# An encoder layer on eight cores: moving the adaLN projection, the latent-attention weights and the rope tables to earlier stages

## The chip, the cores and the metric

The program runs on the 8 cores of one Trainium2 chip (trn2). The batch has 4 sequences of 2048 tokens; cores 2b and 2b+1 work on sequence b, each on 1024 tokens of its own, and both compute the keys and values of all 2048 tokens. No core waits for another. The metric is the device time of the slowest core, in microseconds. On each core PE is TensorE, DVE is VectorE, ACT is ScalarE, POOL is GpSimd and SP is SyncE; each takes its instructions strictly in program order. Transfers with a type conversion (f32 weights in HBM to bf16 in SBUF) are issued by POOL, the others by SP.

## The reference, cut to what matters

```
mod = silu(c) @ w_ada + b_ada                 # w_ada 2048 x 12288, one row c per sequence
shift_m, scale_m, gate_m, shift_f, scale_f, gate_f = split(mod, 6)
h = rmsnorm(x, g_norm_mix) * (1 + scale_m) + shift_m
dq, dk, dv, q_lat, kv_lat, k_pe = split(h @ w_in)          # w_in 2048 x 3904
# group A, 8 heads: rope on a quarter of q, k; two softmax maps; (p0 - lambda p1) @ v; rmsnorm * 0.8
# group B, 8 heads: q = rmsnorm(q_lat) @ w_q_b, kv = rmsnorm(kv_lat) @ w_kv_b, rope on 64 dims
#          of q and on k_pe; softmax((qn.kn + qr.kr) * 192^-0.5) @ v
x = x + gate_m * (concat(A, B) @ w_out)
h = rmsnorm(x, g_norm_ffn) * (1 + scale_f) + shift_f
x = x + gate_f * (square(relu(h @ w_ff1)) @ w_ff2)
return rmsnorm(x, g_final)
```

## The kernel before, in words

**Order of the work.** `Prog.op` and `Prog.dma` write the program by hand, one engine queue each, and put in front of an instruction the waits that its named resources ask for. A read waits for the last writer, a write also for the readers. `Prog.barrier` makes every engine wait for all work so far.

**Stage 0** loads the first 8 of the 24 tiles of w_ada (`ada_load`, `ada_compute`, lines 337 to 352). A tile is 2048 x 512: 4 MB read as f32, 2 MB written as bf16. Its `load_w_cols` (line 300) issues two halves of 256 columns on POOL into one of two slots. Both halves name the resources `fa` and `fb` as written, so POOL waits at the second half until the first has landed. A slot's first half can be issued once the matmuls of the tile that lay there are done. `ada_compute` makes 64 matmuls with one column (line 347), the first 32 on the first half, and DVE adds the bias into `modcols` (line 350). Eight tiles give shift_m and scale_m, then `a1` (line 359).

**Stage A**, in two passes (the other half's 1024 tokens, then the core's own). `make_hT` takes 8 tiles of 128 tokens: SP loads x (1 MB) into one of two buffers, ACT squares and sums (L381, L382), DVE scales to bf16 (L386), PE transposes 16 blocks (L395), and DVE and ACT move them to `hT` with scale and shift (L401, L405). After a barrier `rope_tables` (lines 416 to 434) makes cosine and sine tables: SP broadcasts the positions, a chain of some 20 DVE instructions, and two Sin activations on ACT (L434) for each block of 512 tokens. Then come the projections with w_in (L484, L562).

**Stage B**, differential attention: 16 units (8 heads, 2 blocks of 512 queries) through `attention_unit` (line 609). A unit has 16 steps kt. Step kt issues the scores QK(kt+1) (two matmuls, L646), one exp of 1024 columns on ACT (L620), eight matmuls AV(kt) (L628), and last the extra work registered for that step (`run_stages`). Two score buffers are used in turn, so PE's order is QK0, QK1, AV0, extra0, QK2, AV1, extra1, QK3, and so on. After step 15 DVE copies the accumulators away (L637), on which the next unit's AV(0) waits. The extra work is the finalisation of the previous unit (`s1` at step 1, `s2` with four ACT squares at 4, `s3` at 7 with a POOL power L365, `s4` with four transposes at 10), and one w_ada tile: `ada_load` at step 0, `ada_compute` at step 13. The 16 tiles 8 to 23 so go one to a unit. DVE runs ahead of ACT where its inputs are there, so `s3` takes place before PE is at step 7.

**Stage C**, latent attention. After a barrier POOL loads w_qb and w_kvb, SP the positions, and two rope tables are made on DVE and ACT (`rope_tables`, lines 719 and following). Then PE makes Q, its rotary part, K and V from the latents (L723, L730), DVE and ACT in turn empty the accumulators (L458, L456), and 8 units of `attention_unit` follow.

**Stage D**: output projection (L856) and the feed-forward part (L875, L893), in two blocks of 512 tokens, with weights streamed by POOL.

## Time and profile before

| what | value |
|---|---|
| median of 2 runs | 2877.76 us (2862.9 and 2892.62) |
| the profiled execution | 2855.62 us; its span 2854.6 us on the slowest core |
| spans of the 8 cores | 2837.7 to 2854.6 us |
| mean granted PE clock by core | 0.88 to 0.90 |
| busy PE, PEld, DVE, ACT, POOL | 74, 36, 22, 27, 9% |
| stage 0, w_ada tiles 0 to 7 | 0 to 173 us |
| stage A | 173 to 757 us |
| stage B, 16 units | 757 to 1172 us |
| stage C | 1172 to some 1474 us |
| stage D | from some 1474 us |

Times are from the start of the span. "x32" behind a row means that it merges 32 instructions, with their busy time. "[10.12 <-DMA W_w<-w_ada]" is the idle time of the engine before them and what ended it. A row with a POOL DMA_DIRECT2D is the issue of a transfer, not its landing. PEclk is the granted clock as a share of 2.4 GHz; 0.5 is 1.2 GHz.

### The profile page before, as it was taken

To read this page: it belongs to the slowest core of one execution; us is meant where nothing else is said; L and a number is where in the kernel's file an instruction comes from. 1 tells how busy PE (TensorE), PEld (TensorE's weight loads), DVE (VectorE), ACT (ScalarE), POOL (GpSimd) and SP (SyncE) were. 2 spreads that over 40 slices of the span, in tenths; PEclk is the share of its full clock that TensorE was granted. 3 is DMA by queue.
4 is the path that set the end of the run, shared out by engine and by line. 5 is a ranking of instruction groups with operands and counts; after the bars stand their busy time and mean duration, and the time that the engine had idled before them with its cause. 6 is when DMAs were issued, how large, how long until landed. Compare 5 with 4: busy or idle time off the path is not lost.

```text
span 2854.6 us, 33662 instructions; the slowest of 8 cores (2837.7 to 2854.6 us)
## 1 busy us (share of the span) xinstructions
PE 2114.3 (74%) x12888; PEld 1024.4 (36%) x12888; DVE 632.8 (22%) x1325; ACT 770.3 (27%) x1167; POOL 250.9 (9%) x245
## 2 busy tenths in 40 slices
PE   0125863889878777479977787779995697879997
PEld 0122332334444454224443333334442333334443
DVE  0032535423222222441112311110002411110002
ACT  0051134111376666346640311100001211110001
POOL 0100000000011111000001010101100110101100
PEclk9999986989987887699988898889997898989998
DMA  7965526444376666200038889888899879888896
GB/s 110 118 133 78 71 70 119 63 59 60 45 90 82 82 90 88 46 1 1 1 89 108 97 96 110 95 112 140 133 143 206 103 85 107 100 107 127 139 143 138
DMA packets 392716, 270.02 MB, mean 95 GB/s; under 512 B 9072, under 2 KB 386288, under 8 KB 388336
## 3 DMA queue, kind: packets, MB, share of 16 engines
q0 software_dynamic: 385216, 230.18, 61.9%
q1 hardware_dynamic: 7344, 37.70, 3.9%
q8 instruction: 106, 1.74, 0.3%
q14 instruction: 50, 0.41, 0.1%
HBM read 489.63 MB, written 8.39 MB: 174 GB/s over the span
## 4 chain that ended last, share of the span: by engine, by line
PE 42%; DMA 38%; ACT 8%; issue 6%; DVE 6%; DVEq 0%; POOL 0%; ACTq 0%; POOLq 0%; SPq 0%
DMA E_wd<-w_ff 25%; PE psall L484 8%; PE psall L628 7%; PE psall L893 7%; DMA W_w<-w_ada 6%; PE psall L875 5%; DMA E_wd<-w_out 4%; ACT X_pt L620 4%; PE psall L856 3%; PE psall L562 3%; PE psall L646 2%; PE psall L764 2%; DMA W_w<-w_in 2%; PE psall L767 1%; PE psall L347 1%
## 5 line engine op out<-in xcount | busy, mean ns | idle before, releaser
L875 PE MATMUL psall<-O_oT,E_wd 128*128 128x512 bf16 x2048 | 495.9, 408 | 136.5 <-DMA E_wd<-w_ff 129.1
L893 PE MATMUL psall<-D_hid,E_wd 128*128 128x512 bf16 x2048 | 446.5, 379 | 24.8 <-DMA E_wd<-w_ff 21.1
L620 ACT ACTIVATE X_pt<-psall 128x1024 bf16<-128x1024 f32 x384 | 385.9, 1022 | 179.9 <-PE psall L646 85.1
L875 PEld LDWEIGHTS psall<-O_oT,E_wd 128*128 128x128 bf16 x2048 | 210.2, 104 | 421.8 <-issue 215.7
L628 PE MATMUL psall<-V_V,X_pt 128*128 128x129 bf16 x3072 | 273.8, 240 | 98.1 <-ACT X_pt L620 75.2
L893 PEld LDWEIGHTS psall<-D_hid,E_wd 128*128 128x128 bf16 x2048 | 198.8, 98 | 270.2 <-issue 35.2
L628 PEld LDWEIGHTS psall<-V_V,X_pt 128*128 128x128 bf16 x3072 | 205.8, 106 | 216.0 <-issue 215.2
L484 PE MATMUL psall<-O_hT,W_w 128*128 128x512 bf16 x1088 | 247.5, 383 | 0.0
L879 ACT ACTIVATE E_rbf<-psall 128x512 bf16<-128x512 f32 x128 | 76.4, 597 | 551.6 <-PE psall L875 551.6
L152 POOL DMA_DIRECT2D E_wd<-w_ff x128 | 128.9, 1011 | 1040.2 <-PE psall L875 531.2
L880 DVE SCALAR_TENSOR_TENSOR D_hid<-psall,E_rbf 128x512 bf16<-128x512 f32 x128 | 88.5, 692 | 543.0 <-PE psall L875 439.8
L562 PE MATMUL psall<-W_w,O_hT 128*128 128x512 bf16 x512 | 120.5, 400 | 63.6 <-DMA W_w<-w_in 57.2
L856 PE MATMUL psall<-E_wd,O_oT 128*128 128x512 bf16 x512 | 122.0, 404 | 61.0 <-DMA E_wd<-w_out 53.8
L347 PE MATMUL psall<-P_silu_b,W_w 128*128 128x1 bf16 x1536 | 44.1, 164 | 159.8 <-DMA W_w<-w_ada 159.1
L484 PEld LDWEIGHTS psall<-O_hT,W_w 128*128 128x128 bf16 x1088 | 107.6, 99 | 134.1 <-issue 9.6
L901 ACT ACTIVATE E_yT<-psall,P_modcols 128x512 f32<-128x512 f32 x16 | 10.1, 683 | 463.7 <-PE psall L893 463.7
L909 DVE TENSOR_TENSOR E_xmid<-E_xmid,psall 128x512 f32<-128x512 f32 x32 | 22.0, 688 | 464.1 <-PE psall L906 461.6
L646 PE MATMUL psall<-Q_Q,K_K 64*128 64x512 bf16 x512 | 117.4, 468 | 1.3 <-ACT K_K L446 1.3
L347 PEld LDWEIGHTS psall<-P_silu_b,W_w 128*128 128x128 bf16 x1536 | 42.5, 99 | 160.8 <-issue 160.8
L856 PEld LDWEIGHTS psall<-E_wd,O_oT 128*128 128x128 bf16 x512 | 52.2, 103 | 130.4 <-issue 77.4
L562 PEld LDWEIGHTS psall<-W_w,O_hT 128*128 128x128 bf16 x512 | 52.0, 102 | 130.9 <-issue 76.6
L152 POOL DMA_DIRECT2D W_w<-w_ada x48 | 55.6, 1159 | 363.5 <-DMA W_w<-w_ada 190.4
(162 smaller groups left out, 1422.5 us busy)
## 6 DMA issues: line engine op xcount, KB each, us to landing
E_wd<-w_ff POOLq DMA_DIRECT2D x128, 1024.0 KB, 13.5
W_w<-w_ada POOLq DMA_DIRECT2D x48, 1024.0 KB, 10.6
W_w<-w_in POOLq DMA_DIRECT2D x24, 1024.0 KB, 9.3
X_xst<-x SPq DMA_DIRECT2D x16, 1024.0 KB, 5.9
E_wd<-w_out POOLq DMA_DIRECT2D x16, 1024.0 KB, 11.4
E_xmid<-x SPq DMA_DIRECT2D x8, 1024.0 KB, 14.3
y<-E_xmid SPq DMA_DIRECT2D x8, 1024.0 KB, 7.8
X_posi<-pos SPq DMA_DIRECT2D x8, 256.0 KB, 5.9
```

Source lines behind the costliest of these rows:

```text
L152: e.h.dma_start(out=out, in_=in_).then_inc(self.sems[k], 16)
L347: P.op("pe", lambda e, cc=cc, kc=kc: e.matmul(psum[bank][:, cc:cc + 1], lhsT=s3[:, kc, cc * 128:(cc + 1) * 128], rhs=silu_b[:, kc:kc + 1], ...
L484: P.op("pe", lambda e, kc=kc: e.matmul(psum[b][:], lhsT=s3[:, kc, c0:c0 + 128], rhs=hT[:, kc, blk * 512:(blk + 1) * 512], start=(kc == 0), ...
L562: P.op("pe", lambda e, kc=kc, tt=tt, b=b: e.matmul(psum[b][:], lhsT=hT[:, kc, tt * 128:(tt + 1) * 128], rhs=s3[:, kc, :], start=(kc == 0), ...
L620: P.op("act", lambda e, b0=b0, pb=pb: e.activation(out=pb[:], in_=psum_all[:, b0 * 512:(b0 + 2) * 512], func=AF.Exp, scale=scale), reads=[ ...
L628: P.op("pe", lambda e, a=a, c=c, j=j, kt=kt, hv=hv, pb=pb, st=st: e.matmul(acc_ap(a), lhsT=pb[:, c * 512 + j * 128:c * 512 + (j + 1) * 128 ...
L646: P.op("pe", lambda e, c=c: e.matmul(psum[banks[c]][:], lhsT=Kt[c * 64:(c + 1) * 64, h, kt * 128:(kt + 1) * 128], rhs=Qt[c * 64:(c + 1) * ...
L856: P.op("pe", lambda e, kc=kc, tt=tt, b=b, s3=s3: e.matmul(psum[b][:], lhsT=oT[:, blk, kc, tt * 128:(tt + 1) * 128], rhs=s3[:, kc, :], star ...
L875: P.op("pe", lambda e, kc=kc, cc=cc, b=b, s3=s3: e.matmul(psum[b][:], lhsT=s3[:, kc, cc * 128:(cc + 1) * 128], rhs=h2T[:, kc, :], start=(k ...
L879: P.op("act", lambda e, b=b, rb=rb: e.activation(out=rb[:], in_=psum[b][:], func=AF.Relu), reads=[psn[b]], writes=[rbname])
L880: P.op("dve", lambda e, b=b, rb=rb, f=f: e.scalar_tensor_tensor(out=hid[:, f, :], in0=psum[b][:], scalar=0.0, in1=rb[:], op0=ALU.max, op1= ...
L893: P.op("pe", lambda e, fi=fi, fc=fc, j=j, s3=s3: e.matmul(psum[banks[j]][:], lhsT=s3[:, fi, j * 128:(j + 1) * 128], rhs=hid[:, fc, :], sta ...
```

## The change

Four things are altered.

- The 8 first w_ada tiles are no longer done ahead of stage A. Only the first load is issued there. `make_hT` of the first pass gets a hook: before the transposes of token tile i comes `ada_load(i + 1)` and `ada_compute(i)`. The transposed blocks go to `hT` unscaled (`plain`), `a1` is made behind them, and 16 DVE instructions, one to each 128 x 1024 slice, scale and shift `hT` in place.
- In `attention_unit` QK(0) and QK(1) are issued ahead of the loop, and QK(kt+2) behind AV(kt) and ahead of the extra work, where it was behind it. This holds for stages B and C.
- The w_ada tiles 8 to 23 go two to a unit in the first 8 units: load at step 0, compute at 7, load at 8, compute at 15. Units 8 to 15 have none.
- The loads of w_qb and w_kvb are issued at step 0 of unit 13, and the two rope tables of stage C at steps 2 and 9 of unit 14, into buffers of their own. `rope_tables` gets a buffer `ki` for the integers so that `posi` is free earlier, and `t3` shares `posf`. The region X grows by 2048 bytes.

```
--- before.py
+++ after.py
@@ -240,8 +240,8 @@
     RV = Region(nc, "V", base + 88064, 33280)
     RL = Region(nc, "L", base + 121344, 20480)
     RW = Region(nc, "W", base + 141824, 32768)
-    RX = Region(nc, "X", base + 174592, 34816)
-    assert base + 174592 + 34816 <= nc.sbuf_top, (base, nc.sbuf_top)
+    RX = Region(nc, "X", base + 174592, 36864)
+    assert base + 174592 + 36864 <= nc.sbuf_top, (base, nc.sbuf_top)
 
     bfm = RP.alloc("bfm", [128, 384], BF16)
     ident_b, Rd_b, Rm_b = bfm[:, 0:128], bfm[:, 128:256], bfm[:, 256:384]
@@ -352,12 +352,11 @@
              reads=[psn[bank], "cols"], shared=["modcols"])
 
     ada_load(0)
-    for t in range(8):
-        if t + 1 < 8:
-            ada_load(t + 1)
-        ada_compute(t, next_bank())
-    P.op("dve", lambda e: e.scalar_tensor_tensor(out=a1[:], in0=modcols[:, 16:32], scalar=1.0, in1=cols[:, 0:16], op0=ALU.add, op1=ALU.mult),
-         reads=["modcols", "cols"], writes=["a1"])
+
+    def ada_hook(i):
+        if i + 1 < 8:
+            ada_load(i + 1)
+        ada_compute(i, next_bank())
 
     def rsqrt_cols(n, dim, c0=8):
         P.op("dve", lambda e: e.tensor_scalar(out=ms[:, c0:c0 + n], in0=ss[:, c0:c0 + n], scalar1=1.0 / dim, scalar2=EPS, op0=ALU.mult, op1=ALU.add),
@@ -367,7 +366,7 @@
 
     hT_ctr = [0]
 
-    def make_hT(src_tiles, dst, dst_tok0, acols, shcols, acname, xn_bufs, junk, dst_name):
+    def make_hT(src_tiles, dst, dst_tok0, acols, shcols, acname, xn_bufs, junk, dst_name, plain=False, hook=None):
         cols_of = {}
 
         def stage_a(i):
@@ -397,7 +396,12 @@
                 for j in range(8):
                     kc = g * 8 + j
                     o = dst[:, kc, dst_tok0 + i * 128:dst_tok0 + (i + 1) * 128]
-                    if g == 0:
+                    if plain:
+                        if g == 0:
+                            P.op("dve", lambda e, j=j, o=o: e.tensor_copy(out=o, in_=psum_b[b][:, j, :]), reads=[psn[b]], shared=[dst_name])
+                        else:
+                            P.op("act", lambda e, j=j, o=o: e.activation(out=o, in_=psum_b[b][:, j, :], func=AF.Copy), reads=[psn[b]], shared=[dst_name])
+                    elif g == 0:
                         P.op("dve", lambda e, j=j, kc=kc, o=o: e.tensor_scalar(out=o, in0=psum_b[b][:, j, :], scalar1=acols[:, kc:kc + 1],
                                                                                scalar2=shcols[:, kc:kc + 1], op0=ALU.mult, op1=ALU.add),
                              reads=[psn[b], acname, "modcols"], shared=[dst_name])
@@ -411,16 +415,20 @@
         for i in range(n):
             if i + 1 < n:
                 stage_a(i + 1)
+            if hook is not None:
+                hook(i)
             stage_b(i)
 
-    def rope_tables(tok0, blk, invcol, ctab, stab, posi, posf, t1, t2, t3, tabname):
+    def rope_tables(tok0, blk, invcol, ctab, stab, posi, posf, t1, t2, t3, tabname, ki=None):
         t0 = tok0 + blk * 512
         P.dma("sp", posi[:], pos_d[0:1, t0:t0 + 512].partition_broadcast(128), writes=["posi"])
         P.op("dve", lambda e: e.tensor_copy(out=posf[:], in_=posi[:]), reads=["posi"], writes=["posf"])
         P.op("dve", lambda e: e.tensor_scalar(out=t1[:], in0=posf[:], scalar1=invcol, scalar2=None, op0=ALU.mult), reads=["posf", "cols"], writes=["t1"])
         P.op("dve", lambda e: e.tensor_scalar(out=t2[:], in0=t1[:], scalar1=1.0 / TWO_PI, scalar2=None, op0=ALU.mult), reads=["t1"], writes=["t2"])
-        P.op("dve", lambda e: e.tensor_copy(out=posi[:], in_=t2[:]), reads=["t2"], writes=["posi"])
-        P.op("dve", lambda e: e.tensor_copy(out=t2[:], in_=posi[:]), reads=["posi"], writes=["t2"])
+        kt_ = ki if ki is not None else posi
+        kn_ = "ki" if ki is not None else "posi"
+        P.op("dve", lambda e: e.tensor_copy(out=kt_[:], in_=t2[:]), reads=["t2"], writes=[kn_])
+        P.op("dve", lambda e: e.tensor_copy(out=t2[:], in_=kt_[:]), reads=[kn_], writes=["t2"])
         P.op("dve", lambda e: e.scalar_tensor_tensor(out=t1[:], in0=t2[:], scalar=-C1, in1=t1[:], op0=ALU.mult, op1=ALU.add), reads=["t1", "t2"], writes=["t1"])
         P.op("dve", lambda e: e.scalar_tensor_tensor(out=t1[:], in0=t2[:], scalar=-C2, in1=t1[:], op0=ALU.mult, op1=ALU.add), reads=["t1", "t2"], writes=["t1"])
         for which, tab in ((0, stab), (1, ctab)):
@@ -500,7 +508,15 @@
             def loader(i=i, xt=xt, xname=xname):
                 P.dma("sp", xt[:], x_d[tok0 + i * 128:tok0 + (i + 1) * 128, :], writes=[xname])
             src.append((xt[:], xname, loader))
-        make_hT(src, hT, 0, a1, modcols[:, 0:16], "a1", [(xb[:], [xbn]) for xb, xbn in xnb], junk, "hT")
+        if pas == "other":
+            make_hT(src, hT, 0, a1, modcols[:, 0:16], "a1", [(xb[:], [xbn]) for xb, xbn in xnb], junk, "hT", plain=True, hook=ada_hook)
+            P.op("dve", lambda e: e.scalar_tensor_tensor(out=a1[:], in0=modcols[:, 16:32], scalar=1.0, in1=cols[:, 0:16], op0=ALU.add, op1=ALU.mult),
+                 reads=["modcols", "cols"], writes=["a1"])
+            for kc in range(KC):
+                P.op("dve", lambda e, kc=kc: e.tensor_scalar(out=hT[:, kc, :], in0=hT[:, kc, :], scalar1=a1[:, kc:kc + 1], scalar2=modcols[:, kc:kc + 1],
+                                                             op0=ALU.mult, op1=ALU.add), reads=["hT", "a1", "modcols"], writes=["hT"])
+        else:
+            make_hT(src, hT, 0, a1, modcols[:, 0:16], "a1", [(xb[:], [xbn]) for xb, xbn in xnb], junk, "hT")
         P.barrier()
         RX.reset()
         ctab = [RX.alloc("ctab%d" % i, [128, 512], F32) for i in range(2)]
@@ -509,14 +525,15 @@
         posf = RX.alloc("posf", [128, 512], F32)
         t1 = RX.alloc("t1", [128, 512], F32)
         t2 = RX.alloc("t2", [128, 512], F32)
-        t3 = RX.alloc("t3", [128, 512], F32)
+        t3 = posf
+        kiA = RX.alloc("kiA", [128, 512], I32)
         abufs = [(RX.alloc("ab%d" % i, [128, 2, 512], BF16), "ab%d" % i) for i in range(2)]
         latf = RX.alloc("latf", [128, 4, 512], F32)
         sq = RX.alloc("sq", [128, 512], F32)
         rbc = RX.alloc("rbc", [128, 512], F32)
         tiles = [4, 7, 5, 6, 0, 1, 2, 3] if pas == "own" else [4, 7, 5, 2, 3]
         for blk in range(2):
-            rope_tables(tok0, blk, cols[:, 39:40], ctab[blk], stab[blk], posi, posf, t1, t2, t3, "tab%d" % blk)
+            rope_tables(tok0, blk, cols[:, 39:40], ctab[blk], stab[blk], posi, posf, t1, t2, t3, "tab%d" % blk, ki=kiA)
         for ti, t in enumerate(tiles):
             slot, sname = next_wslot()
             ncols = 512 if t < 7 else 384
@@ -534,7 +551,7 @@
                     proj_fm(s3, sname, 256, blk, b)
                     rope_evac(b, krT[:, tok0 + blk * 512:tok0 + (blk + 1) * 512], "krT", ctab[blk], stab[blk], "tab%d" % blk, Rm_b, abufs)
                 for blk in range(2):
-                    rope_tables(tok0, blk, cols[:, 38:39], ctab[blk], stab[blk], posi, posf, t1, t2, t3, "tab%d" % blk)
+                    rope_tables(tok0, blk, cols[:, 38:39], ctab[blk], stab[blk], posi, posf, t1, t2, t3, "tab%d" % blk, ki=kiA)
             elif t == 6:
                 for blk in range(2):
                     bl = []
@@ -611,10 +628,9 @@
             qk_emit(kt, SB[kt % 2])
 
         QK(0)
+        QK(1)
         started = set()
         for kt in range(16):
-            if kt + 1 < 16:
-                QK(kt + 1)
             pb, pbname = pt[kt % 3]
             b0 = SB[kt % 2][0]
             P.op("act", lambda e, b0=b0, pb=pb: e.activation(out=pb[:], in_=psum_all[:, b0 * 512:(b0 + 2) * 512], func=AF.Exp, scale=scale),
@@ -629,6 +645,8 @@
                         acc_ap(a), lhsT=pb[:, c * 512 + j * 128:c * 512 + (j + 1) * 128], rhs=Vt[:, kt, hv, 0:129],
                         start=st, stop=(kt == 15), skip_group_check=True),
                         reads=[pbname, "V%d" % kt, "Vones"], writes=[psn[OB[a // 3]]])
+            if kt + 2 < 16:
+                QK(kt + 2)
             run_stages(kt)
         for i, b in enumerate(OB):
             n = 3 if i < 2 else 2
@@ -638,6 +656,25 @@
         finalize()
 
     vh = [0, 0]
+
+    wq = wslots[0][:, 0:6144].rearrange("p (a b) -> p a b", a=4)
+    wkv = wslots[1][:, 0:4096].rearrange("p (a b) -> p a b", a=2)
+    qrT = nc.alloc_sbuf_tensor_at("W_qrT", [128, 4, NOWN], BF16, offset=RW.base + 16384 + 8192)
+    ctabC = [RX.alloc("ctabC%d" % i, [128, 512], F32) for i in range(2)]
+    stabC = [RX.alloc("stabC%d" % i, [128, 512], F32) for i in range(2)]
+    posiC = RX.alloc("posiC", [128, 512], I32)
+    kiC = RX.alloc("kiC", [128, 512], I32)
+    posfC = RX.alloc("posfC", [128, 512], F32)
+    t1C = RX.alloc("t1C", [128, 512], F32)
+    t2C = RX.alloc("t2C", [128, 512], F32)
+    abufsC = [(RX.alloc("abC%d" % i, [128, 2, 512], BF16), "abC%d" % i) for i in range(1)]
+
+    def mla_prefetch_weights():
+        P.dma("pool", wq, w_qb_d.rearrange("(kc p) n -> p kc n", p=128), writes=["wslot0", "wslot0a", "wslot0b"])
+        P.dma("pool", wkv, w_kvb_d.rearrange("(kc p) n -> p kc n", p=128), writes=["wslot1", "wslot1a", "wslot1b"])
+
+    def mla_tables(blk):
+        rope_tables(0, blk, cols[:, 39:40], ctabC[blk], stabC[blk], posiC, posfC, t1C, t2C, posfC, "tabC%d" % blk, ki=kiC)
 
     for h in range(8):
         for qb in range(2):
@@ -682,8 +719,16 @@
             vh[0] = h
             vh[1] = h
             it = h * 2 + qb
-            stage(0, lambda it=it: ada_load(8 + it))
-            stage(13, lambda it=it: ada_compute(8 + it, TB))
+            if it < 8:
+                stage(0, lambda it=it: ada_load(8 + 2 * it))
+                stage(7, lambda it=it: ada_compute(8 + 2 * it, TB))
+                stage(8, lambda it=it: ada_load(9 + 2 * it))
+                stage(15, lambda it=it: ada_compute(9 + 2 * it, TB))
+            if it == 13:
+                stage(0, mla_prefetch_weights)
+            if it == 14:
+                stage(2, lambda: mla_tables(0))
+                stage(9, lambda: mla_tables(1))
             attention_unit(qk_emit, 0.125, finalize)
     for kt in range(16):
         run_stages(kt)
@@ -697,25 +742,10 @@
         P.finish("sp")
         return nc, P
 
-    a2f = None
     P.barrier()
     sname, sname2 = "wslot0", "wslot1"
-    wq = wslots[0][:, 0:6144].rearrange("p (a b) -> p a b", a=4)
-    P.dma("pool", wq, w_qb_d.rearrange("(kc p) n -> p kc n", p=128), writes=[sname])
-    wkv = wslots[1][:, 0:4096].rearrange("p (a b) -> p a b", a=2)
-    P.dma("pool", wkv, w_kvb_d.rearrange("(kc p) n -> p kc n", p=128), writes=[sname2])
-    qrT = nc.alloc_sbuf_tensor_at("W_qrT", [128, 4, NOWN], BF16, offset=RW.base + 16384 + 8192)
-    ctab = [RX.alloc("ctabC%d" % i, [128, 512], F32) for i in range(2)]
-    stab = [RX.alloc("stabC%d" % i, [128, 512], F32) for i in range(2)]
-    posi = RX.alloc("posiC", [128, 512], I32)
-    posf = RX.alloc("posfC", [128, 512], F32)
-    t1 = RX.alloc("t1C", [128, 512], F32)
-    t2 = RX.alloc("t2C", [128, 512], F32)
-    t3 = posf
-    abufs = [(RX.alloc("abC%d" % i, [128, 2, 512], BF16), "abC%d" % i) for i in range(1)]
+    ctab, stab, abufs = ctabC, stabC, abufsC
     NB = (0, 1, 2, 3)
-    for blk in range(2):
-        rope_tables(0, blk, cols[:, 39:40], ctab[blk], stab[blk], posi, posf, t1, t2, t3, "tabC%d" % blk)
     for h in range(8):
         for blk in range(2):
             b = next_bank(NB)
@@ -810,7 +840,7 @@
     hid = RD.alloc("hid", [128, 64, 512], BF16)
     gate_bc = RD.alloc("gate_bc", [128, D], F32)
     gfin_bc = RD.alloc("gfin_bc", [128, D], F32)
-    RE = Region(nc, "E", base + 121344, 20480 + 32768 + 34816)
+    RE = Region(nc, "E", base + 121344, 20480 + 32768 + 36864)
     xmid = RE.alloc("xmid", [128, 4, D], F32)
     wsl = [RE.alloc("wd%d" % i, [128, 8192], BF16) for i in range(2)]
     junk = RE.alloc("junkD", [128, D], BF16)
```

## Rows read from the trace of the kernel before

**Rows 1.** The page: its head, and the chain that ended last by engine.

```profile
span 2854.6 us, 33662 instructions; the slowest of 8 cores (2837.7 to 2854.6 us)
...
PE 42%; DMA 38%; ACT 8%; issue 6%; DVE 6%; DVEq 0%; POOL 0%; ACTq 0%; POOLq 0%; SPq 0%
```

**Rows 2.** The page's DMA queues: packets, MB, time as a share of 16 engines' span.

```profile
q0 software_dynamic: 385216, 230.18, 61.9%
q1 hardware_dynamic: 7344, 37.70, 3.9%
```

**Rows 3.** Timeline of stage 0 (start us, busy us, engine, line, operation).

```profile
125.19 2.28 POOL L152 DMA_DIRECT2D W_w<-w_ada  x2 [15.34 <-PE psall L347]
...
142.92 2.28 POOL L152 DMA_DIRECT2D W_w<-w_ada  x2 [15.45 <-PE psall L347]
...
171.50 0.99 PE L347 MATMUL psall<-P_silu_b,W_w 128*128 128x1 bf16 x32 [10.09 <-DMA W_w<-w_ada]
```

**Rows 4.** Timeline: PE after a pair of halves beside two x loads; POOL in stage D.

```profile
20.21 2.29 POOL L152 DMA_DIRECT2D W_w<-w_ada  x2 [17.25 <-DMA W_w<-w_ada]
...
53.19 0.99 PE L347 MATMUL psall<-P_silu_b,W_w 128*128 128x1 bf16 x32 [8.82 <-DMA W_w<-w_ada]
...
1500.00 2.28 POOL L152 DMA_DIRECT2D E_wd<-w_out  x2 [23.28 <-DMA E_wd<-w_out]
```

**Rows 5.** Timeline: last token tile of the first pass of stage A.

```profile
207.95 1.29 DVE L386 TENSOR_SCALAR X_xn<-X_xst,P_rstd 128x2048 bf16<-128x2048 f32 x1 [0.17 <-DVE P_rstd L384]
...
211.35 2.90 ACT L405 ACTIVATE O_hT<-psall,P_modcols,P_a 128x128 bf16<-128x128 bf16 x8 [1.05 <-PE psall L395]
```

**Rows 6.** Timeline of unit 0 of stage B, which has no finalisation.

```profile
760.85 1.03 PE L628 MATMUL psall<-V_V,X_pt 128*128 128x129 bf16 x8 [2.12 <-ACT X_pt L620]
...
769.47 2.28 POOL L152 DMA_DIRECT2D W_w<-w_ada  x2 [10.12 <-DMA W_w<-w_ada]
...
780.63 0.94 PE L347 MATMUL psall<-P_silu_b,W_w 128*128 128x1 bf16 x32 [2.51 <-DMA W_w<-w_ada]
...
786.78 1.14 POOL L152 DMA_DIRECT2D W_w<-w_ada  x1 [15.03 <-DMA W_w<-w_ada]
```

**Rows 7.** Timeline: end of unit 3, most of unit 4.

```profile
853.52 0.61 PE L628 MATMUL psall<-V_V,X_pt 128*128 128x129 bf16 x8 [0.16 <-ACT X_pt L620]
...
857.70 1.03 PE L628 MATMUL psall<-V_V,X_pt 128*128 128x129 bf16 x8 [1.11 <-ACT X_pt L620]
...
860.73 1.03 PE L628 MATMUL psall<-V_V,X_pt 128*128 128x129 bf16 x8 [1.04 <-DVE P_rcp L653]
...
868.81 1.03 POOL L365 TENSOR_TENSOR P_rstd<-P_ms,P_neghalf 128x4 f32<-128x4 f32 x1 [11.68 <-DVE P_ms L363]
869.80 1.19 POOL L152 DMA_DIRECT2D W_w<-w_ada  x1
...
881.24 1.14 POOL L152 DMA_DIRECT2D W_w<-w_ada  x1 [10.25 <-DMA W_w<-w_ada]
```

**Rows 8.** Timeline: AV(0) of unit 8.

```profile
963.25 1.10 PE L628 MATMUL psall<-V_V,X_pt 128*128 128x129 bf16 x8 [1.03 <-DVE P_rcp L653]
```

**Rows 9.** Busy time in windows: window, length, PE, PEld, DVE, ACT, POOL, PEclk, DMA share, GB/s.

```profile
765.30:777.10 11.80, 9.73 (x107) 6.00 (x108) 0.00 (x0) 10.60 (x11) 2.28 (x2) 1.00 0.68 79
861.00:867.00 6.00, 6.00 (x43) 3.43 (x41) 2.00 (x7) 3.82 (x7) 0.00 (x0) 0.51 0.75 99
1300.00:1450.00 150.00, 139.11 (x1250) 70.43 (x1250) 27.17 (x96) 101.64 (x101) 0.00 (x0) 1.00 0.01 1
```

**Rows 10.** Timeline: start of stage C.

```profile
1178.51 0.43 DVE L419 CAST X_posfC<-X_posiC 128x512 f32<-128x512 int32 x1 [6.79 <-DMA X_posiC<-pos]
...
1186.00 1.28 ACT L434 ACT_TABLE_LOAD   x1 [18.27 <-DVE X_t2C L433]
...
1190.73 0.63 ACT L434 ACTIVATE X_ctabC<-X_t2C 128x512 f32<-128x512 f32 x1 [2.81 <-DVE X_t2C L433]
...
1202.31 13.45 PE L723 MATMUL psall<-L_cqT,W_w 128*128 128x512 bf16 x48 [6.62 <-DVE Q_Q L458]
```

## The prediction

> **What bounds the kernel now.** First the page's head and its chain of waits [rows 1]: the span is 2854.6 us, and the chain lies 42% on PE and 38% on transfers. So what the change touches must be read stage by stage. Then its DMA queues [rows 2]: POOL's transfers hold 16 engines for 61.9% of the span, 1767 us for 230.18 MB, which is 8.05 us for a half tile of 1.049 MB written; SP's take 3.1 us for an x tile. A w_ada tile needs 16.1 us of all engines.
>
> The timeline of stage 0 [rows 3] shows how the tiles come: POOL sends the second half of one tile and the first of the next together, waits, and does so again 17.73 us later. PE and DVE are nearly idle, so stage 0 is a stage of transfers, and its last half is there at 171.50. Behind it, the first pass of stage A ends at 214.25 [rows 5], 42.75 us later.
>
> In stage B, unit 0 has no finalisation and shows the plain pace [rows 6, 9]: in the window 765.3 to 777.1 PE runs 107 matmuls, 10.7 steps, so 1.10 us a step, while ACT is busy 10.60 of 11.80 us. The exp bounds a step. AV(0) of unit 0 starts at 760.85, that of unit 8 at 963.25 [rows 6, 8]: 25.3 us a unit, where 16 steps would be 17.6. The rest is the unit's edge, the squares on ACT, the 64 w_ada matmuls, and the clock: in 861 to 867 it is 0.51, the 1.2 GHz level, and 43 matmuls take 6.00 us, 1.40 us a step. In stage C the same kind of edges leave the clock at 1.00 [rows 9].
>
> How a tile comes in stage B is what decides. POOL is blocked by the power (L365) of the finalisation, 8.1 us after AV(0) (860.73 to 868.81) [rows 7]. The first half goes out at 869.80, the second only when the first has landed, at 881.24. A half sent in front of another lands after 11.16 us (769.47 to 780.63), the one behind it after 17.3 (786.78) [rows 6]. Today a tile has 25.3 us, and this chain of 23 us is hidden.
>
> **Part 1, two tiles to a unit (units 0 to 7).** POOL's order becomes: first tile (A), power, second tile (B), next A, next power. B cannot leave before the power, and its matmuls stand at step 15, in front of the next unit, whose squares the next power needs. PE takes its queue in order, so QK, AV and the whole next unit stand behind B. The cycle from power to power:
> - power to B's first half 1.0, first to second half 11.4, landing 11.2 [rows 6, 7];
> - 32 matmuls 0.94 [rows 6]; accumulator copies between the last AV's end and AV(0), 857.70 + 1.03 to 860.73, 2.0 [rows 7], with the bias add 2.2;
> - AV(0) to power 8.1 [rows 7], measured at the low clock, which it has after a wait too.
>
> That is 34.8 us. Next A's second half is still under way when B's first is sent, some 3 us of shared engines; I take 1.5: **36.3 us**. The wait of A at step 7 is inside it: A's second half goes out 28.7 us after B's first and lands near 41, where step 7 is due at 37, and the eight steps behind it still reach step 15 ahead of B's landing at 59. Bounds: 34 from the quickest pieces, 39 with 3 us of sharing and a late A.
>
> Unit 0: A waits at step 7 until 780.6, B's second half goes out at 786.8 and lands at 797.9, so AV(0) of unit 1 is at 801.1, and that of unit 8 at 801.1 + 7 x 36.3 = 1055.2, against 963.25. **+92 us** (77 to 108). What covered the loads, 25 us of attention to a tile, is halved.
>
> **Part 2, units 8 to 15 without tiles.** AV(13) to AV(15) takes 4.18 us around the matmuls (853.52, 857.70) [rows 7], against 2.2 at 1.10 a step: 1.9 us saved. The low clock follows those one-column matmuls; without them, 6 us at 1.40 a step become 4.7, 1.3 less. 3.2 a unit less a little for the edge, **-25 us** (15 if the clock still falls, 28 at best). PE's tile work itself is 64 short matmuls in either place.
>
> **Part 3, QK(kt+2) ahead of the extra work.** QK0, QK1, AV0, QK2, AV1 is PE's order before and after; only extra work changes places with a QK. In units 0 to 7 a wait for data stands over it, in 8 to 15 only four transposes move, in stage C PE is busy 139 of 150 us [rows 9]. 0; covered by the running exp; at worst one QK pair for a unit, 0.4 x 24 = 10.
>
> **Part 4, stage 0 into the first pass.** The tile chain stays: load i + 1 waits for compute i - 1. New beside it are six x loads. Each costs 3.1 us of engines, of which the tile pitch leaves 17.73 - 16.1 = 1.6 free. Bounds: in stage D a half beside 5 MB from SP took 24.5 instead of 11.4 us, 2.6 an MB; the first pair beside two x loads took 33.0 instead of 17.3, 7.8 each [rows 4]. So 6 x 2.6 - 9.6 = 6 up to 6 x 7.8 - 9.6 = 37; I take 12, nearer to the former, as the latter holds the start of all cores at once. Last half at 183.5. Behind it: matmuls 1.0; the last tile's transposes and moves, 209.24 to 214.25, 5.0 [rows 5]; 16 in-place multiplies. Nearest row is L386 [rows 5], 2048 columns in 1.29, so 0.65 for 1024, with the wait for its own result 0.75: 12 (6 at a third of that time, 22 at L386's full 1.29). End at 183.5 + 18 = 201.5: **-13 us** (-24 to +12). The moved norms, squares and moves of tiles 0 to 6, about 5 us a tile as in [rows 5], are hidden under the 17.7 us tile pitch. SP is moved past nothing but w_ada traffic; `epscol` on POOL now follows one load, not eight.
>
> L386 reads f32 from SBUF and writes there. The Trainium skill, "VectorE: DVE Perf Modes", section "Mode 4×_2P — both tricks at once", gives four elements a cycle to a bf16 tensor_scalar with both ends in SBUF; by it the 16 would take some 6 us and part 4 would be -19, the sum +48. No row of before has such an instruction.
>
> **Part 5, tables and weights ahead of stage C.** Gain: the barrier opens at 1171.7 (1178.51 - 6.79), and the fifth group of the Q projection starts at 1202.31 because DVE is held by the tables [rows 10]. Then it starts 16 matmuls after the barrier, 4.5 us at 13.45/48, up to 7 at the low clock: 24 to 26, **-25**. Cost: the Sins stand in ACT's queue ahead of exp(3) and exp(10) of unit 14. The chain from the positions to the end of the second Sin takes 1178.51 to 1191.36, 12.9 us, and exp needs a table load again, 1.28 [rows 10]. At step 2 DVE is free only about when exp(2) ends: 13.5 us of stalled exp, scores, AV. At step 9 DVE has run ahead by some 3.5: 10.7. With the clock after it **+25** (14 to 29). POOL's weight loads are hidden by units 13 to 15, the positions by DVE's earlier work. Net 0 (-11 to +5).
>
> The rule that speaks against this part: the Trainium skill, "ScalarE: Activation LUTs", section "What ACT_TABLE_LOAD costs", puts a switch of sets at about 2.66 us with its drain. The row shows 1.28 before Sin starts; with the page's figure, an estimate, and two more switches than before, the sum would be about 3 to 5 us worse.
>
> **Sum.** 92 - 25 + 0 - 13 + 0 = **+54 us** on the profiled execution's 2855.62, whose span is 1 us less: 2910. That execution and the two timed runs (2862.9, 2892.62) average 2870; the median shown is 22 above the profile. I predict 2870 + 54 = **2924 us**.
>
> **The rivals.**
> - **The loads keep up** (not slower). Two halves sent together land 6.15 us apart [rows 6], so four could need 24.6 us, within a unit. It decides where the cycle falls below 26 us, with B's first half leaving ahead of the power. Then units 0 to 7 pay only a second tile's stalls, 3.1 x 8 = +25, and 25 - 25 - 13 = -13: 2857. Against it: POOL's wait of 10.25 us between halves, the power in its queue [rows 7], and 32.2 us of engine time by rows 2. 0.12.
> - **Contention and clock cost more.** The x loads cost 7.8 each (+25), or units 8 to 15 still fall to the low clock (+10): +64 to +89, about 2950. For it: rows 4, and the clock of 0.51 past a unit's edge; against the second, stage C's 1.00. The Trainium skill, "TensorE: Matmul & The Clock Gate", section "HAM oscillation — how this bites in real kernels", has waits for transfers bring the clock down again and again; the trace agrees only past the short matmuls. 0.20.
> - **The moved tables do not stall ACT**: DVE runs so far ahead that the Sins wait little, 54 - 20 = +34, 2904. Against it, ACT stood idle 18 us for the first Sin when DVE had nothing else [rows 10]. 0.08.
>
> **How the numbers follow.** My sum has 0.55; 0.05 is for what I have not seen. 2% is 57 us, about what a measurement of this kernel can tell; my sum is just inside, so 0.31 of its 0.55 is within and 0.24 slower. With the rivals: faster 0.04, within 0.51, slower 0.45. The unknown terms (15 for the cycle, 10 for part 2, 15 for part 4, 8 for part 5) and the choice of base give about 36 either way, and the upper rival lies inside: 2884 to 2962, leaving out the first rival and the tails.
>
> **What would show it.** AV(0) of unit 1 near 801 less part 4's 13, then every 36 us up to unit 8; PE idle at steps 7 and 15, ended by a w_ada transfer; POOL's issue of B straight behind the power; units 8 to 15 at 22.2 us with a clock above 0.9; a gap on ACT of 13 and 11 us in unit 14; Q projection groups from the barrier on; `hT` ready near 201. It would be wrong if B's first half left before the power, if halves landed under 9 us, or if the first pass ended past 214.

## The result and the profile after

The changed kernel takes 2940.64 us (median of 11 runs), the kernel before 2858.86 us (10 runs). Run side by side, the ratio is **1.0245**, with an interval of 1.0199 to 1.029: the change costs 2.45%, some 70 us. A second set of runs gave 1.0198 (1.0071 to 1.0325). Executions in which the cores of one die ran at a lower clock than the others are left out of every ratio, which is why a ratio is not that of two medians.

The head and the chain of the changed kernel's page, then two rows of its list of cores (span, mean granted clock):

```profile
span 2958.0 us, 33648 instructions; the slowest of 8 cores (2891.9 to 2958.0 us)
...
DMA 47%; PE 36%; DVE 6%; issue 5%; ACT 5%; POOL 0%; DVEq 0%; ACTq 0%; POOLq 0%; SPq 0%
```

```profile
core 0: 2902.1 us, clock 0.896
...
core 6: 2958.0 us, clock 0.891
```

Against [rows 1] the chain has turned over: transfers hold 47% of it, not 38%, and PE 36%, not 42%. Each page is that of its slowest core; over all eight, transfers hold 38 to 42% before and 44 to 48% after. The cores matter too. Seven lie between 2892 and 2908 us and core 6 is 50 us behind them; before, all eight lay within 17 us. So the stages are compared below as means of eight cores, in us. A stage is bounded by its first and last instructions; "ready" is the moment when SP sends the load of the positions behind the pass:

| stretch | before | after | difference |
|---|---|---|---|
| start to `hT` of the first pass ready | 211.1 | 201.0 | -10.1 |
| to POOL's first w_ada issue of stage B | 539.5 | 541.5 | +2.0 |
| to the power (rsqrt) in unit 1 | 37.2 | 53.1 | +15.9 |
| power of unit 1 to power of unit 8 | 176.6 | 253.1 | +76.5 |
| to the last power of stage B | 196.3 | 197.5 | +1.2 |
| to the start of stage D | 303 | 274.5 | -28.5 |
| stage D | 1382 | 1388 | +6 |

The sum is +63. Units 0 to 7 cost more than that, 15.9 + 76.5 = 92.4; the other stretches give 30 back.

**A unit with two tiles.** Timeline of POOL, core 0 of the changed kernel, one cycle (start us, busy us, engine, line, operation, what it waited for), then of PE in the same cycle:

```profile
907.72 1.03 POOL L364 TENSOR_TENSOR P_rstd<-P_ms,P_neghalf 128x4 f32<-128x4 f32 x1 [0.58 <-DVE P_ms L362]
908.71 1.19 POOL L152 DMA_DIRECT2D W_w<-w_ada  x1
924.15 2.28 POOL L152 DMA_DIRECT2D W_w<-w_ada  x2 [14.25 <-PE psall L644]
941.23 1.15 POOL L152 DMA_DIRECT2D W_w<-w_ada  x1 [14.80 <-DMA W_w<-w_ada]
944.68 1.03 POOL L364 TENSOR_TENSOR P_rstd<-P_ms,P_neghalf 128x4 f32<-128x4 f32 x1 [2.30 <-DVE P_ms L362]
945.68 1.18 POOL L152 DMA_DIRECT2D W_w<-w_ada  x1
```

```profile
916.07 0.99 PE L347 MATMUL psall<-P_silu_b,W_w 128*128 128x1 bf16 x32 [3.73 <-DMA W_w<-w_ada]
...
933.74 0.99 PE L347 MATMUL psall<-P_silu_b,W_w 128*128 128x1 bf16 x32 [6.38 <-DMA W_w<-w_ada]
...
936.74 1.02 PE L644 MATMUL psall<-V_V,X_pt 128*128 128x129 bf16 x8 [1.04 <-DVE X_osb L655]
```

The first half of tile B goes out at 908.71, right behind the power at 907.72, where the kernel before sends its only tile [rows 7]. The second goes at 924.15, when the first has landed (923.5; the row names a matmul). PE stands twice for a transfer, at step 7 (to 916.07, the second half of A) and at step 15 (to 933.74, the second half of B). AV(0) of the next unit follows 3.0 us after that, and the next power 7.9 us after AV(0). From power to power it is 36.96 us here, and 253.1 / 7 = 36.2 on average, against 25.2 before. The pieces of those 36.2, averaged over the seven cycles of all eight cores: power to B's first half 1.0, first to second half 12.6, landing 11.6, from there to AV(0) 3.0, to the next power 8.0. More of core 0: PE's waits for w_ada between 760 and 1060 us (us in total, times, longest), and two windows, with and without tiles (columns as in [rows 9]):

```profile
PE psall L347 <- DMA W_w<-w_ada: 84.0, 15, 9.4
```

```profile
800.00:1040.00 240.00, 147.47 (x1896) 96.43 (x1896) 36.92 (x128) 110.65 (x150) 34.79 (x31) 0.74 0.93 114
1070.00:1140.00 70.00, 51.16 (x515) 30.73 (x512) 17.65 (x58) 55.95 (x83) 3.80 (x4) 0.93 0.00 1
```

Fifteen waits of 5.6 us on average. With tiles ACT, which sets the plain pace, is busy 46% of the time and the transfers 93%; without them ACT has 80% and the clock rises from 0.74 to 0.93.

**The tables inside unit 14.** ACT, core 0:

```profile
1175.76 1.02 ACT L636 ACTIVATE X_pt<-psall 128x1024 bf16<-128x1024 f32 x1 [0.49 <-PE psall L683]
1184.99 1.28 ACT L442 ACT_TABLE_LOAD   x1 [8.21 <-DVE X_t2C L441]
...
1189.72 0.63 ACT L442 ACTIVATE X_ctabC<-X_t2C 128x512 f32<-128x512 f32 x1 [2.81 <-DVE X_t2C L441]
1190.37 1.28 ACT L636 ACT_TABLE_LOAD   x1
...
1205.51 1.28 ACT L442 ACT_TABLE_LOAD   x1 [3.49 <-DVE X_t2C L441]
...
1210.89 1.28 ACT L636 ACT_TABLE_LOAD   x1
```

Between 1176.78 and 1191.67 no exp runs, 14.9 us, and at the second table none for 10.2 us, 25 us in all. In return, the Q projection of stage C now starts as soon as DVE's last copy is there, after 1.2 us of idle time, where before the fifth group came at 1202.31, 30 us past the barrier [rows 10]:

```profile
1251.48 0.58 PE L712 MATMUL psall<-P_bfm,X_onb 128*128 128x128 bf16 x4 [8.19 <-DVE X_onb L707]
1253.28 11.96 PE L753 MATMUL psall<-L_cqT,W_w 128*128 128x512 bf16 x43 [1.21 <-DVE O_oT L713]
```

**The end of the first pass.** Core 0, across engines:

```profile
182.87 0.99 PE L347 MATMUL psall<-P_silu_b,W_w 128*128 128x1 bf16 x32 [11.78 <-DMA W_w<-w_ada]
...
187.26 10.36 DVE L516 TENSOR_SCALAR O_hT<-O_hT,P_a,P_modcols 128x1024 bf16<-128x1024 bf16 x16 [1.19 <-ACT O_hT L403]
198.50 0.33 SPq L152 DMA_DIRECT2D X_posi<-pos  x1
```

The last half is there at 182.87, against 171.50 [rows 3]; the 16 multiplies take 10.36 us, 0.65 from start to start; SP issues the position load of the next block, which waits for the pass, at 198.50. Core 0 is thus 16.7 us earlier than before (215.2); the mean over the cores, 10.1, is what the table has. The durations alone, without what lies between two instructions (ns: lowest, median, highest), of these multiplies and of others of DVE in the same kernel that read and write SBUF:

```profile
L516 DVE TENSOR_SCALAR O_hT<-O_hT,P_a,P_modcols x16: 546/546/548, 187.3 to 197.1; 128x1024 bf16<-128x1024 bf16 x16
...
L693 DVE TENSOR_SCALAR X_ob<-X_osb,P_rcp x64: 278/281/289, 786.1 to 1247.3; 128x128 f32<-128x128 f32 x64
...
L426 DVE TENSOR_SCALAR X_t<-X_posf,P_cols x8: 486/486/488, 202.4 to 540.6; 128x512 f32<-128x512 f32 x8
...
L427 DVE TENSOR_SCALAR X_t<-X_t x8: 427/427/428, 203.0 to 541.3; 128x512 f32<-128x512 f32 x8
...
L385 DVE TENSOR_SCALAR X_xn<-X_xst,P_rstd x16: 1285/1286/1746, 41.5 to 431.0; 128x2048 bf16<-128x2048 f32 x16
```

### The profile page after: what moved, and what is told of

Same layout as the page of the kernel before. It is cut to its first block, busy times and chain, and to the rows that moved or that the text cites. A ratio compares the mean times of both kernels' runs of the same rounds, so it can differ in the third digit from the quotient of the medians.

```text
span 2958.0 us, 33648 instructions; the slowest of 8 cores (2891.9 to 2958.0 us)
## 1 busy us (share of the span) xinstructions
PE 2123.6 (72%) x12888; PEld 1026.6 (35%) x12888; DVE 632.9 (21%) x1341; ACT 761.4 (26%) x1169; POOL 253.9 (9%) x245
## 4 chain that ended last, share of the span: by engine, by line
DMA 47%; PE 36%; DVE 6%; issue 5%; ACT 5%; POOL 0%; DVEq 0%; ACTq 0%; POOLq 0%; SPq 0%
DMA E_wd<-w_ff 28%; DMA W_w<-w_ada 13%; PE psall L492 8%; PE psall L644 5%; DMA E_wd<-w_out 5%; PE psall L923 4%; PE psall L905 4%; PE psall L579 3%; PE psall L886 2%; ACT X_pt L636 2%; PE psall L794 2%; PE psall L683 2%; PE psall L797 1%; DMA W_w<-w_in 1%; PE psall L474 1%
## 5 line engine op out<-in xcount | busy, mean ns | idle before, releaser
L931 ACT ACTIVATE E_yT<-psall,P_modcols 128x512 f32<-128x512 f32 x16 | 10.1, 684 | 477.0 <-PE psall L923 477.0
L886 PEld LDWEIGHTS psall<-E_wd,O_oT 128*128 128x128 bf16 x512 | 53.1, 105 | 135.0 <-issue 85.0
## 6 DMA issues: line engine op xcount, KB each, us to landing
W_w<-w_in POOLq DMA_DIRECT2D x24, 1024.0 KB, 10.2
```

What stands on the lines that cost most here:

```text
L886: P.op("pe", lambda e, kc=kc, tt=tt, b=b, s3=s3: e.matmul(psum[b][:], lhsT=oT[:, blk, kc, tt * 128:(tt + 1) * 128], rhs=s3[:, kc, :], star ...
```

## The experiments

Each ran beside the kernel before on the same chip; the sets lie on different chips, so a time is set against its own set. "A unit" is the mean over eight cores of the stretch from power to power.

**The changed kernel once more.**

> The changed kernel once more, on the chip of the next three, so that they are compared with it there. By the first comparison: 55 to 65 us above the kernel before on cores that nothing disturbs, with one core some 40 us later than the others in about a third of the executions.

2936.69 us against 2896.39; ratio 1.0198. The stretches come again: units 1 to 8 take 253.8 us, the rest of stage B 197.5. What the mean of the stages does not explain is the late core. In 4 of 10 executions of the changed kernel in the first set one core is 35 to 50 us behind the next one; five of the other six took 2913 to 2920, and the sixth, the median of the set, has a core that is 16 us late. Here none of three has one over 21 us. In the kernel before, 1 of 15 executions on the chip of the next experiments has a core more than 25 us late, and 2 of 16 on the chips of the later ones.

**Spread the tiles at one a unit.** The rest of the change stays, but for the loads of w_qb and w_kvb, which move from unit 13 to unit 15.

```diff
-            if it < 8:
-                stage(0, lambda it=it: ada_load(8 + 2 * it))
-                stage(7, lambda it=it: ada_compute(8 + 2 * it, TB))
-                stage(8, lambda it=it: ada_load(9 + 2 * it))
-                stage(15, lambda it=it: ada_compute(9 + 2 * it, TB))
+            for n in range(16):   # load at step 15n, use at step 15n + 13
+                ...
```

> The changed kernel with the w_ada tiles 8 to 23 back to one at a time: a tile every 15 steps (load at global step 15n, compute at 13 + 15n), so that the last is done in unit 14 and the latent weights are loaded at step 0 of unit 15. Everything else of the change stays. Theory (the two-tile cycle through POOL's queue and PE's order costs 92 to 99 us, and the tile-free units give 25 back): units 0 to 7 fall from 36 to about 26 us each, units 8 to 15 rise by 3; stage B some 70 to 75 us shorter than in the changed kernel, total 2830 to 2850, at or below the kernel before. Rival (the time was lost to something else, such as the order of QK, the tables in unit 14 or engine time shared with other cores): less than 30 us come back, total above 2880.

2876.79 us against 2853.01, ratio of the runs compared 1.0001 (0.9951 to 1.005). Units 1 to 8 take 174 us instead of 253, the others 211 instead of 197. So the 36 us cycle goes with the second tile. The time is above what was expected, again by a late core: in 5 of 6 executions one core is last by 29 to 50 us, and the median over the cores is 2815 us, 90 below the changed kernel's and 24 below before. By the slowest core, which is what counts, the rest of the change gives nothing.

**Only the two tiles.** The kernel before with the five lines of stage() above.

> The kernel before with only the w_ada schedule of stage B changed: two tiles to a unit in units 0 to 7, none after. Stage 0, order of QK, tables and latent weights as before. Theory: units 0 to 7 at 36 us, AV(0) of unit 8 some 92 to 99 us later than before, units 8 to 15 at 22 us (25 earlier), total 2858 + 70 = 2925 to 2935. Rival (the other parts of the change bring the loss, the loads keep up): within 15 us of the kernel before.

3001.62 us, ratio 1.0173 (1.004 to 1.0306), from two of the six executions, of 2910.80 and 2915.01 us. Units 1 to 8 take 256 us with the old order of QK too. Units 8 to 15 take 171.7 us, 21.5 each. Window of core 4 in the latter:

```profile
1070.00:1210.00 140.00, 101.36 (x1048) 61.40 (x1046) 39.30 (x128) 110.34 (x159) 6.04 (x6) 0.95 0.00 1
```

The clock is 0.95 and ACT busy 79%. Against 196.3 before, units without tiles save 24.6 us.

**Halves that do not wait for each other.** The changed kernel; `load_w_cols` writes, for w_ada tiles in stage B, only the name of its own half.

```diff
-        P.dma("pool", s3[:, :, 0:h], src[:, :, 0:h], writes=[sname + "a", sname + "fa", sname + "fb"])
-        P.dma("pool", s3[:, :, h:ncols], src[:, :, h:ncols], writes=[sname + "b", sname + "fa", sname + "fb"])
+        # in a copy of load_w_cols that ada_load calls for tiles 8 to 23
+        P.dma("pool", s3[:, :, 0:256], src[:, :, 0:256], writes=[sname + "a"])
+        P.dma("pool", s3[:, :, 256:512], src[:, :, 256:512], writes=[sname + "b"])
```

> The changed kernel, where in stage B the second half of a w_ada tile no longer waits for the first to land (the two halves name only their own columns). Theory one (POOL's wait between halves is a third of the cycle): B's halves go out together behind the power and land 17.3 us later in place of 22.6, the cycle falls from 36 to about 31 or 32 us, units 0 to 7 give back 28 to 35 us, total 2880 to 2890. Theory two (the engines' time of 32.2 us for two tiles is what binds, by the queue's share): the cycle stays above 34.5, less than 12 us come back. Theory three (the power ahead of B alone makes the cycle): as one, with PE's wait at step 15 still there, 5 us or more in each unit.

2883.34 us, ratio 1.0097 (1.0075 to 1.012). Units 1 to 8: 229 us, 32.7 a unit. The wait between halves was worth 3.5 us a unit, no more.

**And tile B sent at step 0 too**, ahead of the power, on top of that.

```diff
-                stage(8, lambda it=it: ada_load(9 + 2 * it))
+                stage(0, lambda it=it: ada_load(9 + 2 * it))
```

> The changed kernel with free halves in stage B, and with the second tile of a unit also loaded at step 0, ahead of the power in POOL's queue; computed at step 15 as before. Free halves alone left a cycle of 32.5 us (pow to pow over 7 units: 228 us). Theory one (what is left is the engines' time for two tiles, 32.2 us by the queue's share of the kernel before): the cycle stays between 30.5 and 33 us, total within 10 us of the kernel with free halves only, 2865 to 2885. Theory two (the power ahead of B's first half still sets the cycle): it falls to 27 us or less, another 35 us back, total below 2850.

2970.5 us, ratio 1.02 (1.0031 to 1.0368), from few executions that scatter from 2921 to 3037. The profiled one, of 2921.19 us, tells more: 213.6 us for units 1 to 8, 30.5 a unit, and seven cores between 2852 and 2895 us with one at 2920. The windows, core 4, take five whole cycles each, from the power in unit 2 to that in unit 7: the changed kernel, the free halves, and this run.

```profile
822.10:1004.00 181.90, 117.39 (x1460) 76.47 (x1460) 30.10 (x105) 86.81 (x121) 28.00 (x25) 0.71 0.93 116
```

```profile
835.70:1004.70 169.00, 109.17 (x1460) 71.74 (x1460) 30.28 (x105) 87.01 (x121) 28.10 (x26) 0.76 1.06 127
```

```profile
817.20:973.00 155.80, 111.29 (x1460) 72.90 (x1460) 30.26 (x105) 87.19 (x121) 28.25 (x26) 0.78 1.19 137
```

The transfers' share adds up the times of packets, and here it passes 1, so it does not say by itself whether the engines have time left. Counted in half microseconds over the same cycles of all eight cores, the packets' time falls under 30% of the 16 engines in 23% of the stretch in the changed kernel, in 12% with free halves and in 1% here. Free halves alone thus still leave gaps; with nothing in POOL's queue to hold the loads there are none, and two tiles still need 30.5 us, a little less than the 32.2 that [rows 2] gave. That is the floor of this schedule, 5 us above the 25.2 us of a unit before. So of the 11.0 us by which a unit grew, 5.3 are the engines' time, 3.5 the wait between halves and 2.2 the place behind the power.

**Stage 0 back in front of the first pass**, the rest of the change as it is (the old loop over eight tiles, the scaling fused into the moves out of PSUM).

> The changed kernel with stage 0 and the first pass of stage A as in the kernel before: eight w_ada tiles first, then the norms, no in-place multiplies. Theory (the overlap is worth 13 us, the trace of core 0 shows 17, of the other cores 5 to 22): 13 us slower than the changed kernel, 2925 to 2945 where undisturbed. Rival (the six x loads beside the w_ada tiles make one core late, as core 6 in the profile, so that the slowest core gains nothing): same or faster than the changed kernel by the slowest core, and cores closer together at the start of stage B, within 15 us instead of 34.

2913.4 us, ratio 1.0162 (1.0029 to 1.0294). `hT` is ready at 210.3 us instead of 201.0, but stage D takes 1375 instead of 1383 (without core 6): in these two traces eight of the nine microseconds are given back there. At the end nothing is left that could be told from the scatter: the executions without a late core took 2908.5 to 2916.1 us here and 2913.0 to 2919.7 with the overlap. All cores start stage B within 17.5 us of each other, not 34, near the rival's 15; but one of the four executions has a core 50 us late all the same, without any x load beside the tiles.

**Tables and weights back in stage C.** The changed kernel with the calls at units 13 and 14 removed and, behind the barrier:

```diff
     P.barrier()
     ...
+    mla_prefetch_weights()
+    mla_tables(0)
+    mla_tables(1)
```

> The changed kernel with the loads of w_qb and w_kvb and the two rope tables of stage C back behind the barrier at its start; everything else of the change stays. Theory (the Sins in the exp queue cost 25 us in unit 14, stage C gains 28): units 8 to 15 fall from 197 to 171 or 172 us (as with only the two tiles changed), stage C rises from 275 to 303, total within 6 us of the changed kernel, 2 or 3 us slower. Rival one (the moved tables stall nothing, the whole gain of stage C counts): 25 us slower. Rival two (they are what made the change slow): 20 us or more faster.

2926.16 us, ratio 1.0167 (1.0053 to 1.0281), where the changed kernel in the same set has 1.0198. The units from 8 on take 170.1 us instead of 197.5, and the stretch up to stage D 301.5 instead of 274.6. Moved out, the tables give back 27 us at one place and cost 27 at the other.

**QK(kt+2) ahead of the extra work, alone.** The kernel before with

```diff
         QK(0)
+        QK(1)
         started = set()
         for kt in range(16):
-            if kt + 1 < 16:
-                QK(kt + 1)
             ...
+            if kt + 2 < 16:
+                QK(kt + 2)
             run_stages(kt)
```

> The kernel before with only the order in attention_unit changed: QK(0) and QK(1) ahead of the loop, QK(kt+2) ahead of the step's extra work. Theory (only the 64 w_ada matmuls of 1.74 us now run beside an exp instead of ahead of it, so at most 1 us in each of the 16 units of stage B, nothing in stage C): 0 to 15 us faster, 2840 to 2860 where undisturbed, clock of stage B unchanged near 0.81. Rival (the order also keeps the clock up behind the short matmuls, as the shorter units with one tile every 15 steps might say): 25 us or more faster, clock of stage B above 0.87.

2826.09 us against 2875.92, ratio **0.9854** (0.9814 to 0.9895): of the two parts that ran alone, the one that helps. Units 1 to 8 take 159.9 us (22.8 each) instead of 176.6, the others 176 instead of 196.3. One window of core 2, of the kernel before and of this one:

```profile
810.00:1140.00 330.00, 260.01 (x2992) 163.62 (x2990) 79.46 (x266) 228.41 (x315) 43.24 (x39) 0.81 0.68 85
```

```profile
800.00:1130.00 330.00, 254.82 (x3348) 165.14 (x3346) 88.35 (x295) 252.21 (x351) 45.46 (x41) 0.94 0.72 91
```

The granted clock is 0.94, not 0.81, and ACT is busy 252 us, not 228. The two timelines of PE, core 2, around the w_ada matmuls, again before and this one:

```profile
877.85 1.75 PE L347 MATMUL psall<-P_silu_b,W_w 128*128 128x1 bf16 x64
879.52 0.61 PE L646 MATMUL psall<-Q_Q,K_K 64*128 64x512 bf16 x2
880.06 1.05 PE L628 MATMUL psall<-V_V,X_pt 128*128 128x129 bf16 x8
881.58 1.02 PE L628 MATMUL psall<-V_V,X_pt 128*128 128x129 bf16 x8 [0.47 <-ACT X_pt L620]
```

```profile
853.88 0.39 PE L647 MATMUL psall<-Q_Q,K_K 64*128 64x512 bf16 x2
854.20 1.75 PE L347 MATMUL psall<-P_silu_b,W_w 128*128 128x1 bf16 x64
855.82 1.07 PE L627 MATMUL psall<-V_V,X_pt 128*128 128x129 bf16 x16
856.82 0.61 PE L647 MATMUL psall<-Q_Q,K_K 64*128 64x512 bf16 x4
858.67 0.69 PE L627 MATMUL psall<-V_V,X_pt 128*128 128x129 bf16 x8 [1.25 <-DVE X_osb L638]
859.30 0.39 PE L647 MATMUL psall<-Q_Q,K_K 64*128 64x512 bf16 x2
```

Before, a QK pair behind the one-column matmuls takes 0.61 instead of 0.39 us and AV 1.05 instead of 0.61, and ACT waits for both; the rows stay so until 865 behind the w_ada matmuls of the unit before. In the new order the scores that the next exp needs are computed before the 64 matmuls, so these lie beside an exp, and two AV steps stand ready behind them (16 matmuls in one row). At 859 the QK pair is back at 0.39; the half rate is left only for some 3 us a unit, from 866 on, behind the wait for the squares. Within the changed kernel this gain cannot be had in units 0 to 7, where PE stands for a transfer whatever the order (256 us with the old order, 253 with the new), nor in units 8 to 15, which have no tiles (171.7 and 170.1).

**A version built from these.** The changed kernel with one tile every 15 steps as above, the loads of w_qb and w_kvb in unit 15, halves that do not wait for each other in all stages, and the two Sins of each table held back to step 15 of unit 15, where DVE has long left their arguments.

```diff
-        P.dma("pool", s3[:, :, 0:h], ..., writes=[sname + "a", sname + "fa", sname + "fb"])
+        P.dma("pool", s3[:, :, 0:h], ..., writes=[sname + "a"], shared=[sname + "fa", sname + "fb"])
...
+            if it == 15:
+                stage(15, mla_sins)
```

> A version meant to beat both: one w_ada tile every 15 steps of stage B, the two halves of every weight tile in all stages free of one another (each names as written only its own part, the other kind of part as shared), the latent weights loaded in unit 15, the arguments of the four Sins left by DVE in the table buffers and the Sins run together behind exp(15) of unit 15; stage 0 in the first pass and the order of QK as in the changed kernel. Theory: against one tile every 15 steps (2815 on its middle core) the Sins give back some 20 us in unit 14, the first w_in load of each pass 5, stage 0 some 10, and in stage D, where PE waits 150 us for halves of w_ff, up to 100: 2690 to 2780. Rival (stage D is bound by PE and by the 16 engines, not by the wait between halves): 2775 to 2795.

2720.39 us against 2896.39, ratio 0.9465 (0.9341 to 0.9589). `hT` is ready at 184 us, and stage D takes 1267 to 1316 us instead of 1382. Windows of stage D, core 0, before and this one:

```profile
1760.00:2000.00 240.00, 198.59 (x857) 86.84 (x858) 23.50 (x34) 20.33 (x34) 26.19 (x26) 0.92 0.88 116
```

```profile
1700.00:1950.00 250.00, 223.23 (x994) 100.29 (x1013) 23.04 (x34) 22.15 (x37) 30.03 (x31) 0.96 1.05 135
```

In these windows the transfers' share goes from 0.88 to 1.05, and PE's busy share from 83% to 89%. Over the whole of stage D, mean of the cores, PE is idle for 206 us instead of 276 and busy for 1084 instead of 1106.

**The free halves alone**, in the kernel before.

> The kernel before with only this changed: the two halves of a weight tile no longer wait for one another, in all stages. Theory (the best version's gain over one tile every 15 steps comes from here): stage D falls from 1382 us to the 1270 to 1315 that the best version has, stage 0 by 10, the first projections of each pass by 5; 2730 to 2765 in all. Rival (stage D gains only with the cores out of step, or from the other edits): above 2800.

By the rule for ratios one of its four executions is left, so there is none; it took 2765.53 us against the set's 2875.92. Its stage D lies between 1287 and 1324 us, and `hT` is ready at 195, but units 1 to 8 take 178 us, no less than before. The gain of the version above is mainly this edit, which the change does not contain.

**That version with stage 0 in front of the first pass again.**

> The best version with stage 0 ahead of the first pass, as in the kernel before. Theory (the overlap of stage 0 is worth 6 to 10 us on the average core): the first pass ends at 200 to 205 instead of 185, 2 to 20 us slower than the best version, 2715 to 2740. Rival (the x loads beside the tiles bring one late core in most executions, and the slowest core counts): no slower, 2690 to 2715, and the slowest core within 15 us of the second.

2724.49 us, ratio 0.9522 (0.9424 to 0.962), against 0.9465 in another set: `hT` is ready at 192.4 instead of 184.3, and the median over cores is 2697 to 2704 against 2686 to 2693. The overlap is worth at most some 10 us; the intervals overlap, so the slowest core does not show it.

**That version with one tile at steps 0 and 13 of each unit**, as in the kernel before, and the two weight loads of stage C in unit 15.

> The best version so far with the w_ada tiles back where the kernel before has them, one to a unit in all 16 units, computed at step 13; w_kvb is loaded at step 0 of unit 15 and w_qb at step 14. With the order of QK alone this schedule had units of 22.7 and 22 us (158 us for 7 units, 175 for 8), where a tile every 15 steps has 24.6 and 24 (172 and 192). Theory (the short matmuls cost less at step 13 than at the wandering steps 12 down to 0, where they meet the squares, the power and the transposes of the finalisation): stage B 25 to 30 us shorter than in the best version, w_qb costs at most 5 at the start of stage C, total 2680 to 2700. Rival (the 15-step pitch is not what lengthens those units; with free halves more transfers fall on them): no gain, 2710 to 2730.

2705.2 us against 2933.01, ratio **0.9437** (0.9383 to 0.9491), the lowest of all, though its interval overlaps that of the first version. Units 1 to 8 take 161.6 us and the clock in its window of core 5 is 0.92. Stage B is some 16 us shorter than in the first version, not 25 to 30; 11 of them are in units 1 to 8, where a mean clock of 0.88 to 0.95 by core stands against 0.87 to 0.91. The page's head and its queue, and the window:

```profile
span 2696.8 us, 33679 instructions; the slowest of 8 cores (2651.3 to 2696.8 us)
...
q0 software_dynamic: 385216, 230.18, 70.7%
```

```profile
800.00:1080.00 280.00, 211.78 (x2726) 136.32 (x2723) 89.50 (x273) 206.92 (x287) 40.77 (x37) 0.92 0.73 93
```

Units 8 to 15 take 190.3 us, where the order of QK alone had 176. Of these 14 us 13 lie between the powers of units 13 and 15, around the tables of unit 14, though the Sins are no longer there. PE, core 5:

```profile
1075.19 1.84 PE L347 MATMUL psall<-P_silu_b,W_w 128*128 128x1 bf16 x64 [7.29 <-DVE O_oT L725]
```

DVE's chain for a table stands ahead of the copy that this step waits for. So the tables have a second price in stage B, through DVE and not through ACT; it was not run alone.

## Why the prediction was right

The forecast was +54 us and 2924; measured are +63 by the means of the stages and 2940.64.

- **Part 1, two tiles to a unit**, forecast 36.3 us from power to power and +92 us up to unit 8: measured 36.2 and +92.4. The pieces agree too: first to second half and landing 24.2 us (11.4 + 11.2, and 1.5 for sharing, make 24.1), to AV(0) 3.0 (3.1), to the power 8.0 (8.1). The mechanism is in the rows as the prediction had it, B's load behind the power and its matmuls ahead of the next unit, and one tile a unit takes it away. Only the wait at step 7 was to hide inside the cycle; it lasts 3.7 us, and the steps behind it still reach step 15 ahead of B, so it does hide.
- **Part 2, no tiles in units 8 to 15**, forecast -25: -24.6 alone. The 196.3 us became 197.5 in the changed kernel because the tables lie there.
- **Part 3, the order of QK**, forecast 0: right for the changed kernel (253 against 256 us, 170.1 against 171.7), and for the reasons given, a wait for data in units 0 to 7 and no tiles in the rest. It says nothing of the order by itself. Alone it is worth 17 us in units 1 to 8 and 20 in the rest. The change spends what parts 2 and 3 offer only once: units without tiles (21.3 to 21.5 us) and units with a tile in the new order (22.0) both come to much the same pace, so taking the tiles out of a unit gains 0.7 us where the order is right. The prediction priced the low clock of the one-column matmuls (1.3 us a unit) and did not ask whether the new order already removes it.
- **Part 4, stage 0 in the first pass**, forecast -13, last half at 183.5, `hT` at 201.5: on core 0, whose rows the forecast used, the half came at 182.9 and `hT` was ready at 198.5, -16.7; over the eight cores it is 201.0 and -10. The 12 us for the multiplies were 10.4, by luck (below). But at the end of the program nothing of the gain can be shown: what is gained at 201 is mostly given back in stage D. This step was mis-sized, by taking the gain of one stage as that of the whole.
- **Part 5, tables**, forecast +25 and -25: +27 and -27. The first stall was 14.9 us (13.5 forecast), the second 10.2 (10.7). That DVE's chain alone, without the Sins in the way, would still cost some 13 us in a unit was not thought of.
- **The rivals.** The loads do not keep up; even with nothing to hold them a unit takes 30.5 us, not under 26. The 32.2 us of engine time that spoke against it add up packets that overlap, yet they come within 2 us of that. The clock past the tiles is 0.93 to 0.95, so the second rival fails there, and the x loads moved core 0's last half only to 182.9. The tables do stall ACT.
- **The base and the last core.** 2870 was taken for the kernel before; it is 2858.86, 11 less. The stages' sum is 9 more than forecast, and the late cores lift the median by some 20 us over the executions without one (2913 to 2920). The first error hides half of the last, so that 2940.64 lies only 17 above 2924 is in part luck. On which side of 2% the loss lies, to which the forecast gave near equal chances, stays open too (1.99 to 2.9%).

The two rules of the Trainium skill that the prediction weighed came out as follows. The prediction took 0.65 us for a multiply from L386's 1.29 for twice the columns. The durations above split that figure: with one scalar from memory 128, 512 and 2048 columns take 281, 486 and 1286 ns, that is 214 ns and 0.52 a column, and the scalar itself costs 59 of them (427 without, 486 with). At this pace 1024 columns would take 750 ns; half the time a column and a second such scalar give 540, an estimate from the same rows, and the multiply takes 546. The Trainium skill, "VectorE: DVE Perf Modes", section "Mode 4×_2P — both tricks at once", gives such a bf16 tensor_scalar four elements a cycle. The trace agrees in that a column costs about half of what it does in the f32 rows; how many elements a cycle that is, no row says. What made it 10.4 us and not the 6 that the prediction drew from the rule is the part that does not shrink with the columns, and the 0.11 us between two of them: the 12 came near with a pace too slow and the fixed part left out. At both tables a switch of sets shows as 1.28 us, with the next function starting 0.02 us later; the further microseconds of the Trainium skill, "ScalarE: Activation LUTs", section "What ACT_TABLE_LOAD costs", are in no row of this kernel.

What nothing here settles is why one core is late. It occurs in the one-tile version too, in 2 of 9 executions of the version with free halves in stage B, and in 1 of 4 of each of the two versions with stage 0 ahead of the first pass, so the x loads beside the tiles are not needed for it. In the three traces that hold such a core (the changed kernel, free halves, and tile B at step 0) its first pass is 10 to 18 us longer than the middle of the others and its stage D 29 to 39 us. No experiment separated a cause.

## What to carry to other kernels

Before work is packed closer, set the spacing of its transfers (here 15 to 16 us of all engines to a tile, and a queue that a wait can block) against the time of the unit that is to hide them; what is gained where the work left is paid for where it went. Put the matmuls whose result the next engine waits for ahead of any extra work in PE's queue; this alone was 1.5%, and within the larger change it could not be seen, so each part is worth a run of its own. And read the waits between transfers for those that no data demands: halves that waited for each other by their names cost more than everything that this change moved (some 110 us, by one execution).

## What the runs showed of the hardware

- The order of a few short matmuls holds or loses the clock: 64 one-column matmuls with ACT waiting behind them left 0.81 over 330 us, the same 64 beside a running exp left 0.94. The order is not all: with a tile every 15 steps, where they fall on changing steps, units 1 to 8 have 0.87 to 0.91 with the new order too.
- Loads of 1.05 MB a piece by POOL's queue: with a wait between the halves of a tile the 16 engines' share is 0.93 in stage B and 0.87 in stage D; with free halves it is 1.06 in stage B, with gaps left, and 1.00 to 1.01 in stage D; without gaps it is 1.19, with two tiles in 30.5 us. In stage D free halves are worth 1382 us against some 1290 to 1300.
- A tensor_scalar of DVE has a part that does not shrink: 128 columns of f32 take 281 ns, 2048 take 1286, and 1024 of bf16 in place 546. A scalar from memory adds 59 ns.
- A gain early in the program need not reach its end: nine microseconds of a first pass came back as eight in the stage in which all cores load w_ff, by one trace of each kernel.
